# Sample attention: key transposes placed between the low passes, low value passes one chunk later

## The edit

The transposes of page 0 of a chunk's keys are placed between the four low value passes of the chunk five back, and those of page 1 between the four low score passes of the chunk before. High passes of both products are issued first, as a block, and wait only for the high parts. Low value passes thus run an iteration later than their high passes, and the pipeline has one iteration more (`WEIGH_LOW` = 5, before 4). The transposes of pages 2 and 3 stay blocks of four, now apart from each other. ScalarE and VectorE get the same instructions in another order, that of the turned pages. Transfers, rings and buffers are as they were.

```diff
--- before.py
+++ after.py
@@ -2304,6 +2304,7 @@
         block = stack.enter_context(nc.Block())
         MADE = 10
         CLEARED = 5
+        WEIGH_LOW = 5
 
         def rows(slot):
             return slice(slot * R, (slot + 1) * R)
@@ -2527,7 +2528,8 @@
                         halves_new(s // PER)
                 if is_chunk(g):
                     high(g, 0)
-                    high(g, 1)
+                if odd and is_seg(s):
+                    exp(s)
                 if g == 1:
                     act.wait_ge(mask_done, 1)
                     act.copy(mask[:].rearrange("p n t -> p (n t)"), x_ps[0:R]).then_inc(mask_ready, 1)
@@ -2536,6 +2538,9 @@
                     act.dma_start(dn_raw[HEADS:2 * HEADS], new_neg[:]).then_inc(dn_loaded, 16)
                 if is_chunk(g - 1):
                     place(g - 1)
+                if is_chunk(g):
+                    high(g, 1)
+                if is_chunk(g - 1):
                     move(g - 1)
                 if c == 1 and n < DEC_BATCH:
                     if n == 0:
@@ -2546,12 +2551,11 @@
                     act.copy(addend_n[R:P], x_ps[R:P, 0:SAMPLE]).then_inc(new_moved, 1)
                 if is_chunk(g):
                     high(g, 2)
-                    high(g, 3)
-                if odd and is_seg(s):
-                    exp(s)
                 if is_chunk(g - 1):
                     fetch(g - 1)
                     take(g - 1)
+                if is_chunk(g):
+                    high(g, 3)
                 if c == 5 and 1 <= n <= DEC_BATCH:
                     divide_low(n - 1)
                 if c == 6 and 1 <= n <= DEC_BATCH:
@@ -2664,12 +2668,13 @@
                     take_new(n)
                 if odd and is_seg(s):
                     reduce(s)
-                if is_chunk(g):
-                    low_keys(g, 0)
-                if odd and is_seg(s):
                     swap(s)
-                if is_chunk(g):
-                    low_keys(g, 1)
+                    running(s)
+                if not odd and is_seg(s):
+                    low(s, 0)
+                    low(s, 1)
+                    if first_seg(s):
+                        low_new(s // PER)
                 if g == 1:
                     dve.wait_ge(new_summed, 1)
                     dve.tensor_scalar(new_neg[:], p_ps[0:HEADS, P:P + SAMPLE], -1.0, None, ALU.mult).then_inc(new_step, 1)
@@ -2679,13 +2684,8 @@
                     dve.tensor_tensor(new_neg[:], new_neg[:], new_hi[:].bitcast(F32), ALU.subtract).then_inc(new_step, 1)
                     dve.wait_ge(made, MADE + 2)
                     dve.tensor_copy(lift_r[:], lift[:]).then_inc(lift_ready, 1)
-                if odd and is_seg(s):
-                    running(s)
-                if not odd and is_seg(s):
-                    low(s, 0)
-                    low(s, 1)
-                    if first_seg(s):
-                        low_new(s // PER)
+                if is_chunk(g):
+                    low_keys(g, 0)
                 if is_chunk(g - 3):
                     high_values(g - 3)
                 if g == 1:
@@ -2694,10 +2694,12 @@
                     dve.wait_ge(pre_vector, 4)
                     dve.tensor_tensor(vn_lo[:], tok[:, 2], vn_hi[:].bitcast(F32), ALU.subtract).then_inc(pre_vector, 1)
                 if is_chunk(g):
+                    low_keys(g, 1)
                     low_keys(g, 2)
-                    low_keys(g, 3)
                 if not odd and is_seg((g - 6) // 2):
                     keep((g - 6) // 2)
+                if is_chunk(g):
+                    low_keys(g, 3)
                 if 1 <= n <= DEC_BATCH and c == 2:
                     sums(n - 1, 0)
                     sums(n - 1, 1)
@@ -2712,32 +2714,53 @@
 
         @block.tensor
         def _(pe):
-            def turn(g, j):
+            def may_turn(g, j):
                 if j == 0:
                     pe.wait_ge(k_loaded[g % RING], 16 * CP * (g // RING + 1))
                 wait_from(pe, klo_ready, g * CP + (j - 1))
+
+            def turn_pair(g, j, pair):
+                mm = pe.transpose(t_ps[:, j % 2, pair * PAGE:(pair + 1) * PAGE], k_raw[:, g % RING, j, pair * P:(pair + 1) * P], ident[:])
+                if pair == PAIRS - 1:
+                    mm.then_inc(turned, 1)
+
+            def turn(g, j):
+                may_turn(g, j)
                 for pair in range(PAIRS):
-                    mm = pe.transpose(t_ps[:, j % 2, pair * PAGE:(pair + 1) * PAGE], k_raw[:, g % RING, j, pair * P:(pair + 1) * P], ident[:])
-                mm.then_inc(turned, 1)
-
-            def score(n, out, hi, lo):
+                    turn_pair(g, j, pair)
+
+            def q_pair(n, pair):
+                return q_of(n)[:, pair * P:(pair + 1) * P]
+
+            def score_high(g):
+                n, slot = g // CHUNKS, g % 2
+                pe.wait_ge(khi_ready, g * CP + CP)
+                pe.wait_ge(q_placed, 4 * (n + 1))
+                wait_from(pe, taken, g - 1)
                 for pair in range(PAIRS):
-                    q = q_of(n)[:, pair * P:(pair + 1) * P]
-                    pe.matmul(out, q, hi(pair), start=(pair == 0), stop=False, skip_group_check=True)
-                    mm = pe.matmul(out[0:R], q[:, 0:R], lo(pair), start=False, stop=(pair == PAIRS - 1), skip_group_check=True)
-                return mm
-
-            def first_passes(g):
+                    pe.matmul(s_ps[:, slot], q_pair(n, pair), kT_hi[:, slot, pair], start=(pair == 0), stop=False, skip_group_check=True)
+
+            def score_low_and_turn(g):
                 n, slot = g // CHUNKS, g % 2
                 pe.wait_ge(klo_ready, g * CP + CP)
-                pe.wait_ge(q_placed, 4 * (n + 1))
-                wait_from(pe, taken, g - 1)
-                score(n, s_ps[:, slot], lambda pair: kT_hi[:, slot, pair], lambda pair: kT_lo[:, slot, pair]).then_inc(scored, 1)
+                if is_chunk(g + 1):
+                    may_turn(g + 1, 1)
+                for pair in range(PAIRS):
+                    if is_chunk(g + 1):
+                        turn_pair(g + 1, 1, pair)
+                    mm = pe.matmul(s_ps[0:R, slot], q_pair(n, pair)[:, 0:R], kT_lo[:, slot, pair], start=False, stop=(pair == PAIRS - 1),
+                                   skip_group_check=True)
+                mm.then_inc(scored, 1)
 
             def score_new(n):
                 wait_from(pe, pnlo_ready, n)
                 pe.wait_ge(mask_ready, 1)
-                score(n, x_ps[:, 0:SAMPLE], lambda pair: kn_hi[:, pair], lambda pair: kn_lo[:, pair]).then_inc(new_scored, 1)
+                out = x_ps[:, 0:SAMPLE]
+                for pair in range(PAIRS):
+                    q = q_pair(n, pair)
+                    pe.matmul(out, q, kn_hi[:, pair], start=(pair == 0), stop=False, skip_group_check=True)
+                    mm = pe.matmul(out[0:R], q[:, 0:R], kn_lo[:, pair], start=False, stop=(pair == PAIRS - 1), skip_group_check=True)
+                mm.then_inc(new_scored, 1)
 
             def third_pass(g):
                 pe.wait_ge(moved, g + 1)
@@ -2763,39 +2786,50 @@
                     mm = pe.transpose(p_ps[:, j * P:(j + 1) * P], probs[:, s % 2, j * PAGE:(j + 1) * PAGE], ident[:])
                 mm.then_inc(p_turned, 1)
 
-            def weigh(w, half):
+            def weigh_high(w):
                 s, slot = divmod(w, 2)
-                if half == 0:
-                    pe.wait_ge(plo_ready, w + 1)
-                    if slot == 0:
-                        wait_from(pe, kept, s - 1)
-                pe.wait_ge(vlo_ready, 2 * w + half + 1)
                 out = o_ps[:, s % 2]
-                if half == 0 and slot == 0 and first_seg(s):
+                pe.wait_ge(plo_ready, w + 1)
+                pe.wait_ge(vhi_ready, w + 1)
+                if slot == 0:
+                    wait_from(pe, kept, s - 1)
+                if slot == 0 and first_seg(s):
                     pe.wait_ge(pnlo_ready, s // PER + 1)
                     pe.wait_ge(pre_vector, 5)
                     k = slice(0, SAMPLE)
                     pe.matmul(out, pn_both[k], vn_hi[k], start=True, stop=False, skip_group_check=True)
                     pe.matmul(out[0:R], pn_both[k, 0:R], vn_lo[k], start=False, stop=False, skip_group_check=True)
-                for j in range(half * (CP // 2), (half + 1) * (CP // 2)):
+                for j in range(CP):
                     begin = slot == 0 and j == 0 and not first_seg(s)
-                    end = slot == 1 and j == CP - 1
                     pe.matmul(out, p_both[:, slot, j], v_hi[:, slot, j], start=begin, stop=False, skip_group_check=True)
-                    mm = pe.matmul(out[0:R], p_both[:, slot, j, 0:R], v_lo[:, slot, j], start=False, stop=end, skip_group_check=True)
-                if half == 1:
-                    mm.then_inc(weighed, 1)
+
+            def weigh_low_and_turn(w):
+                s, slot = divmod(w, 2)
+                g = w + WEIGH_LOW
```

(30 more changed lines are left out.)

## The computation

```python
k_past = cache_k[l][page_table].reshape(bs, past_len, A_HEADS, A_HEAD_DIM)
v_past = cache_v[l][page_table].reshape(bs, past_len, A_HEADS, A_HEAD_DIM)
...
def fox_attention(q, k, v, fq, fk, q_pos, k_pos):
...
        s = jnp.einsum('bqhd,bkhd->bhqk', qi, k, preferred_element_type=jnp.float32) * scale
        s = s + fi.transpose(0, 2, 1)[..., :, None] - fk_t[..., None, :]
        mask = k_pos[None, :] <= pi[:, None]
        s = jnp.where(mask, s, -jnp.inf)
        p = jax.nn.softmax(s, axis=-1)
        return jnp.einsum('bhqk,bkhd->bqhd', p.astype(v.dtype), v)
```

## Baseline

| | us |
|---|---|
| time, median of 3 runs (lowest, highest) | 3514.9 (3512.66, 3516.16) |
| profiled execution: time, span | 3511.37, 3509.6 |
| TensorE busy over the span | 3369.2 (96%) |
| VectorE, ScalarE, GpSimd busy | 2194.4, 1782.2, 1663.9 |

### Its profile

One profiled execution on the slowest core, in us unless ns is written; L12 is line 12 of the kernel. 1 busy time (PEld: TensorE's weight loads), 2 busy tenths in 40 slices (PEclk: granted clock), 3 DMA queues, 4 the chain that ended last, 5 costly groups with the idle time before them and its releaser, 6 DMA issues. The chain is left out here.

```text
span 3509.6 us, 54504 instructions
## 1 busy us (share of the span) xinstructions
PE 3369.2 (96%) x17111; PEld 2664.7 (76%) x17111; DVE 2194.4 (63%) x3610; ACT 1782.2 (51%) x3705; POOL 1663.9 (47%) x1239
## 2 busy tenths in 40 slices
PE   7899999999999999998999998999999998899999
PEld 6678887788787878886677676777777776778787
DVE  3425566777555556554777773888888887544432
ACT  4411222554423474645677776777777775311222
POOL 2411314153455354210688876777777777222100
PEclk9999999999999999998999999999999999999999
DMA  7878787888888887888011115999999996544422
GB/s 263 314 223 280 227 262 250 275 309 282 268 272 267 280 279 255 250 243 229 13 29 45 43 37 179 345 345 345 347 346 344 347 352 238 207 162 165 145 87 84
DMA packets 426005, 810.17 MB, mean 231 GB/s; under 512 B 97741, under 2 KB 119157, under 8 KB 425738
## 3 DMA queue, kind: packets, MB, share of 16 engines
q1 hardware_dynamic: 413650, 799.67, 68.3%
q10 hardware_dynamic: 11520, 5.12, 0.5%
q0 software_dynamic: 576, 2.10, 0.2%
HBM read 674.11 MB, written 132.67 MB: 230 GB/s over the span
## 5 line engine op out<-in xcount | busy, mean ns | idle before, releaser
L1495 PE MATMUL prj_z_ps<-prj_w_hi,prj_h_ring 128*128 128x512 f32 x1792 | 724.2, 404 | 11.1 <-DMA prj_h_ring<-hops_scratch 6.6
L1497 PE MATMUL prj_z_ps<-prj_w_hi,prj_h_ring 128*128 128x512 f32 x1792 | 703.3, 392 | 0.0
L1496 PE MATMUL prj_z_ps<-prj_w_lo,prj_h_ring 128*128 128x512 f32 x1792 | 701.6, 391 | 0.0
L1928 POOL TENSOR_TENSOR pa_p_lo<-pa_probs,pa_p_hi 128x512 fp32r<-128x512 f32 (+1 forms) x320 | 370.6, 1178 | 111.3 <-ACT pa_p_hi L1940 107.3
L1495 PEld LDWEIGHTS prj_z_ps<-prj_w_hi,prj_h_ring 128*128 128x128 f32 x1792 | 339.0, 189 | 80.8 <-issue 7.0
L2566 DVE TENSOR_TENSOR sa_kT_lo<-sa_t_ps,sa_kT_hi 128x512 fp32r<-128x512 f32 x512 | 334.1, 682 | 100.1 <-ACT sa_kT_hi L2457 97.8
L1497 PEld LDWEIGHTS prj_z_ps<-prj_w_hi,prj_h_ring 128*128 128x128 f32 x1792 | 338.2, 189 | 74.7
L1496 PEld LDWEIGHTS prj_z_ps<-prj_w_lo,prj_h_ring 128*128 128x128 f32 x1792 | 339.3, 189 | 66.6
L2436 POOL TENSOR_TENSOR sa_v_lo<-shared_v_early,sa_v_hi 128x1024 fp32r<-128x1024 f32 x130 | 310.5, 2411 | 102.1 <-DVE sa_v_hi L2572 101.8
L2436 POOL TENSOR_TENSOR sa_v_lo<-sa_v_late,sa_v_hi 128x1024 fp32r<-128x1024 f32 x126 | 301.2, 2412 | 82.1 <-DVE sa_v_hi L2572 82.0
L2457 ACT CAST sa_kT_hi<-sa_t_ps 128x512 fp32r<-128x512 f32 x512 | 278.2, 595 | 75.2 <-PE sa_t_ps L2720 69.7
(11 more groups left out here) (439 smaller groups left out, 7413.3 us busy)
## 6 DMA issues: line engine op xcount, KB each, us to landing
prj_h_ring<-hops_scratch SPq DMA_DIRECT2D x448, 512.0 KB, 4.6
arena_k_raw<-in_cache_k_dram SPq DMA_DIRECT2D x512, 256.0 KB, 4.1
shared_v_early<-in_cache_v_dram SPq DMA_DIRECT2D x260, 256.0 KB, 4.4
sa_v_late<-in_cache_v_dram SPq DMA_DIRECT2D x252, 256.0 KB, 4.4
z_scratch<-prj_z_sb SPq DMA_DIRECT2D x224, 256.0 KB, 5.5
prj_raw<-in_w_main_dram SPq DMA_DIRECT2D x104, 256.0 KB, 5.9
arena_mg<-z_scratch SPq DMA_DIRECT2D x48, 512.0 KB, 4.8
hops_scratch<-prj_h_ring SPq DMA_DIRECT2D x32, 512.0 KB, 6.1
```

The lines of the kernel that those rows point to most:

```text
L1495: pe.matmul(out, h[:, 0, k], hi, start=(k == 0), stop=False)
L1496: pe.matmul(out, h[:, 0, k], lo, start=False, stop=False)
L1497: mm = pe.matmul(out, h[:, 1, k], hi, start=False, stop=(k == HK - 1))
L1928: pool.tensor_tensor(p_lo[:, s % P_RING, 0:w], probs[:, s % P_RING, 0:w], p_hi[:, s % P_RING, 0:w].bitcast(F32), ALU.subtract).then_inc(pl ...
```

## A guess before measuring

Bound by TensorE, DMA engines close behind: 0.25 us per chunk from hidden loads, limited by DMA and less 0.1 us for VectorE, leaves about 0.1 us, 13 us in all; drain under 2 us. Predicted 3502 us, range 3478 to 3532.

## Measured

Run time went up by 2.1%.

The changed kernel takes 3590.96 us, median of 4 runs (3587.64 to 3595.13), against 3515.53 for the kernel before (median of 4; the 3514.9 given ahead is the median of 3 of them): 75 us or 2.1% slower, ratio 1.0213 with a 95% interval of [1.0196, 1.0231]. The profiled execution has a span of 3589.4 us.

A forecast was written before the change was run, and what follows sets the result against it.

The forecast's parts named there:

- single pages would be waited for more often: Key pages 2 and 3: they wait for their buffers more often under VectorE's new order; 0.1 us per chunk taken back.
- Its chunk of 6.02 us: Sample attention before the change: 6.02 us from one first score pass to the next, in one unbroken TensorE stream.
- the hidden weight loads: TensorE, transposes behind 512-column low passes: 0.07 us instead of 0.10, 8 of 16 per chunk, saving 0.25 us, 32 us over 128.
- the handshake: Key pages' buffers: VectorE's reduction, swap and running maximum in one run make pages 2 and 3 wait, 0.1 us per chunk.
- Its rival: TensorE at single-page handshakes: stalls of 0.4 us per chunk outweigh the hidden loads, about 3535 us; chance of slower 0.25.
- cap by the DMA engines: Sample attention's transfers: at 359 GB/s a chunk takes 5.93 us, capping the gain at 28 us; at 350 GB/s, 9 us.

## Looking back

### Why the prediction was wrong

The forecast was a small gain, 3502 us, and the kernel lost 75 us.

**What held.** Sample attention is bound by TensorE and there the change acts. The forecast also said that single pages would be waited for more often, which they were. Its chunk of 6.02 us "in one unbroken stream" is one beside a change of sample, with a hole of 0.21 us (transposes due at 2409.02 started at 2409.23); ordinary chunks of the kernel before take 5.69 and 6.16 us. No term of the sum rests on it.

**First step that failed: the hidden weight loads.** A transpose behind a 512-column low pass was priced at 0.07 us instead of 0.10, for 32 us in all. It costs 0.11: low pass and transpose start every 0.34 us, of which the pass is 0.23. In a block eight transposes take 0.80 us to the next pass, and the pass behind them is 0.09 late as well (0.32 to its successor instead of 0.23), so they too cost 0.11 each. The forecast left out those 0.09 us, and it took the overlap as new: in a block the loads run ahead as well (in the kernel before eight loads start at 2442.63, their transposes at 2442.86). With interleaving or with blocks, the two stretches of a chunk that hold pages 0 and 1 take 3.76 us. Where eight transposes per chunk were interleaved, pages kept in pairs and with the copies in nearly the order of before, the kernel took 3523 us and an ordinary chunk as long as before: nothing was gained, in a kernel that lost only 7 us. The Trainium skill (TensorE: Matmul & The Clock Gate, "Back-to-back issue gap") gives about 81 ns per matmul of 128 columns in a sustained stream with weight loads; the trace here has 110 ns for these float32 transposes, and that decides.

**Second step that failed, and the larger: the handshake was sized at 0.1 us per chunk.** It is 0.64: two ordinary chunks take 13.14 us in the changed kernel and 11.85 in the one before. The forecast took the 0.1 us for VectorE's new order and had no term for ScalarE's. Its rival, a stall of 0.4 us per chunk at the single-page handshakes and 3535 us, had this mechanism and was still too small. The terms of the sum were TensorE's issue times; what mattered was the time from a page's last transpose to the next use of its buffer, against all that ScalarE and VectorE have in their queues in between. A page needs 0.59 us on ScalarE and 0.69 on VectorE at the least. Without stalls page 1 ends 1.6 us ahead of page 3 (0.35 for page 2, 1.01 for the high value passes, 0.24 for the third pass) and page 2 ends 1.9 us ahead of the next page 0. That would do for one page. But page 1, spread between the low score passes, is finished only as those are, and page 2 0.35 us later, so that page 1's copy, the move of the low scores and page 2's copy come due at once (the move is ScalarE's copy of the low scores, for which the third score pass waits), 1.8 us of ScalarE, and VectorE's 0.69 follow. In an odd chunk ScalarE stood 1.02 us at the exponential besides, waiting for VectorE's running maximum, with page 1's copy behind it. The Trainium skill (PSUM — Partial Sum Buffer, "Engine vs sequencer instructions") says that ScalarE's and VectorE's queues are strictly first in, first out; the trace agrees, with those 1.02 us. Some 0.6 us of them would be GpSimd's: the running maximum of 128 values takes 0.22 us where GpSimd is idle and 0.84 us in this chunk, where it ends together with GpSimd's subtraction for the low values.

**The main cause of the 75 us**: TensorE stalls at the handshakes of the key pages, by 0.64 us per chunk, since the copies of single, spread-out pages queue on ScalarE behind each other and behind the exponential. It has three parts; runs show the first two, 47 us, and the third is read from traces.

- About 22 us come from the orders. With the exponential behind page 2's copy, page 0's low part ahead of the running maximum, the turn of the probabilities behind page 0 of the next chunk and their copies behind that page's, interleaving kept, the kernel took 3569 us. Half of this edit does nothing: with the exponential only moved behind the low scores, the third pass waited no more, page 0 waited instead, and the time was 3597; with page 0's low part ahead besides, 3595, though the running maximum then took 0.22 us. That the orders are bad in themselves is seen in the kernel with pairs: with ScalarE's and VectorE's new orders of the odd chunks put on top it lost 170 us (3693 against 3523). There the running maximum took 1.50 us, until GpSimd's subtraction ended, the exponential waited 2.15 us for it, and I estimate 34 us for the granted clock, which fell behind the holes in 22 odd chunks (one takes 10.29 us with the fall and another 8.73 without).
- 25 us come from the interleaving. In that kernel at 3569 us, pages 0 and 1 turned as blocks of four instead, and nothing else changed, gave 3544 us. Between low passes the last of a page's four transposes starts 1.03 us behind the first, in a block some 0.3, so page 1 is finished together with the low score passes and its copy, the move and page 2's copy queue up; TensorE's own stream is no shorter for it.
- 27 us are left over the kernel before. In that run ordinary chunks take 11.91 us for two, as before, and the excess stands at the change of sample, where a chunk takes 8.28 us that took 7.12 in the kernel before. There VectorE does the sums, and three of its steps have become longer: 1.71, 1.76 and 2.71 us on average, where the kernel before has 0.73, 0.90 and 1.25. The first ends together with GpSimd's subtraction, page 0's low part is made behind it, and page 2 waits 0.99 us. ScalarE's eight stores (2.70 us to issue) are there in both kernels. That the new pace of single pages puts this work beside GpSimd's and leaves no time for it is read from the traces; no run took the work away.

These parts hold in this order of undoing; with the orders kept, taking away the interleaving alone gave nothing (3605 us): the exponential, with page 1's copy behind it, then stood 2.21 us waiting for the running maximum.

**What didn't matter.** The later low value pass is not the main cause: kept, with pairs, it is in the 3523 us; and copying page 0 ahead of the halves of the probabilities, whose second copy waits for that pass, gave nothing (3607 us). The forecast's cap by the DMA engines was never reached: they moved 313 GB/s instead of 346. Whether it would hold a faster kernel wasn't tried.

### What to carry to other kernels

Before spreading short matmuls between long ones, find in the trace what a short one costs in a block, the pass behind it included; if start to start the sum is the same, there is nothing to hide. Count the time from a buffer's last write to its next one against everything that the copying engines have queued there, in order, above all what waits for another engine: spreading the writes moves the last one later and shortens exactly that time. When undoing one part of a schedule changes nothing, look where the wait has gone before calling that part harmless; here each of two parts hid the other. And where a tiny VectorE instruction takes long, set its end against GpSimd's timeline.

### What the runs showed of the hardware

The weights of a transpose are loaded while the low pass in front of it runs, yet the pair still takes 0.34 us, the sum of both alone. The weight loads of the changed kernel:

```profile
2420.46 0.14 PEld L2723 LDWEIGHTS sa_t_ps<-arena_ident,arena_k_raw 128*128 128x128 f32 x1
2420.69 0.14 PEld L2751 LDWEIGHTS sa_s_ps<-sa_kT_lo,sa_q_both 128*64 128x64 f32 x1
```

The transpose's load starts at 2420.46, 0.22 us ahead of the transpose (2420.68). That is no gain over a block, where the loads run ahead as well: in the kernel before eight start at 2442.63 and their transposes at 2442.86. What sets the 0.11 us of a transpose is left open.

VectorE's running maximum, one column of 128 values, took from 0.22 to 1.17 us in the changed kernel. At least 49 of the 54 in its trace ended within 0.06 us of the end of a GpSimd subtraction for the low values (2.4 us each). With the page's low part ahead of it, where GpSimd is idle, 53 of 54 took 0.22 us. VectorE's subtractions that read keys from PSUM keep their 0.69 us beside the same GpSimd instructions. So some VectorE instructions end only with GpSimd's; the running maximum, which reads SBUF alone, is one. No run took GpSimd's work away.

TensorE's granted clock fell from the level of 2.4 GHz to that of 1.2 GHz behind two holes of 0.66 and 1.49 us in one chunk (0.68 on average from 2608 to 2612 us), but not each time: the next odd chunk had the same holes and kept 1.00.
